# Gate matrix of a routed expert layer: two of four dense token tiles are written by indirect accumulating DMAs into zeroed memory instead of one-hot products, and the lookup of key numbers uses XOR and minimum

## The chip, the cores and the metric

One Trainium2 chip, one core of it. The metric is the device time of the whole program in microseconds (us), all of it one launch. The engines named below are TensorE (PE, and PEld for its weight loads), VectorE (DVE), ScalarE (ACT), GpSimd (POOL) and SyncE (SP), which issues most DMAs.

## The reference, cut to what matters

The program is one layer of a decoder for 1024 prompt tokens and 32 sample tokens. The change lies in its last part, PEER: every token picks, in each of 8 heads, 16 of 16384 one-neuron experts, and sums their outputs.

```python
def peer(h, lp):
    q = (xt @ lp['peer_wq']).reshape(M, PEER_HEADS, 2, PEER_QHALF).astype(jnp.float32)
    s = jnp.einsum('mhpd,hpnd->mhpn', q, lp['peer_keys'].astype(jnp.float32))
    s1, i1 = lax.top_k(s[:, :, 0], PEER_TOPK)        # 16 of 128 first keys
    s2, i2 = lax.top_k(s[:, :, 1], PEER_TOPK)        # 16 of 128 second keys
    cand = (s1[..., :, None] + s2[..., None, :]).reshape(M, PEER_HEADS, PEER_TOPK * PEER_TOPK)
    cidx = (i1[..., :, None] * PEER_NKEYS + i2[..., None, :]).reshape(M, PEER_HEADS, PEER_TOPK * PEER_TOPK)
    top, j = lax.top_k(cand, PEER_TOPK)
    idx = jnp.take_along_axis(cidx, j, axis=-1).reshape(M, PEER_HEADS * PEER_TOPK)
    wts = jax.nn.softmax(top, axis=-1).reshape(M, PEER_HEADS * PEER_TOPK)
    ...
        u = jnp.take(pu, ii, axis=0)
        act = jax.nn.gelu(jnp.einsum('md,mkd->mk', xx, u), approximate=False)
        vv = jnp.take(pv, ii, axis=0)
        return jnp.einsum('mk,mkd->md', (act * ww).astype(xx.dtype), vv)
```

A gate matrix G holds, for every expert and token, the sum of the weights `wts` with which that token picked that expert in its 8 heads, and zero elsewhere. With G the layer is `(gelu(x @ U^T) * G) @ V`, over all experts.

## The kernel before, in words

The program runs its stages one after the other, with all engines meeting at each stage's end: modulation, projection, GLA, RWKV (`rwkv`), merge, routes (`peer_routes`), experts (`peer_experts`).

Of the 8 prompt tiles of 128 tokens, 4 are "dense": they go through all 16384 experts by matmul, with G. The other 4 tiles (32 "units" of a tile and a head) and the samples gather their rows of `peer_u` and `peer_v` with indirect DMAs of POOL into a ring, and DVE does the dot products and sums.

**The routes stage** walks through slots r = 0 to 33. In slot r, PE computes the queries and key scores of the next slot: one dense route and one unit route (`q_b`, `s_b`), and in the eight slots r = 23 to 30 a sample route as well. Scores of unit and sample routes go to memory (`sc`, two buffers `sc_out`, stored by SP at L2197); ACT, which copies them out of PSUM at L2242, waits for the store before last. Scores of dense routes stay, and DVE picks: `Router.keys` finds the top 16 of both halves for route r, woven with `Router.pairs` for route r-1, which adds the 16x16 candidates, takes the top 16 of them, splits each position into two digits of 4 bits and looks up the key numbers that the digits stand for. That lookup is a table of 2x16x16: is the digit equal to the place (L2086), times the key number (L2090), summed (L2094).

From slot 9 on, DVE, PE and ACT also make G of the tile whose 8 routes are complete, in batches of 4 tokens: 32 batches a tile, 4 batches a slot, and the last tile's 32 batches all in slot 33. In a batch DVE builds two one-hot matrices (`route_AB`: one operation at L2309, four at L2315), PE multiplies them (L2405, 4 products of 128x128), and ACT copies the product to SBUF (L2283). Every 16 batches, half a tile (64 tokens by 16384 experts, 4 MB) is stored by SP in 4 DMAs of 1 MB (L2207), each run of which in memory is two experts of 64 tokens, 512 B. The stage ends when all stores have landed.

**The experts stage** loads, for each pair of expert tiles, `gt` from G in one DMA of 512 KB (L2491: 4 KB for each of 128 partitions). PE does the scores (L2777) and sums (L2787, L2797) of the dense tiles in a fixed order with the units. DVE also computes, with the same `Router`, the picks of 32 unit and 8 sample routes from the stored scores.

**The rwkv stage** has 8 passes (pairs of heads). In a pass SP stores and loads small tiles, in a fixed order. Towards the end of a pass it waits for the state (`S_ready`) before it stores it at L1291.

Of the kernel before, what the change touches and what calls it, by code (L numbers as in the profile page):

```python
# [28 lines left out]
P = 128  # L29
# [1088 lines left out]
def rwkv(nc, t, consts, ahead):  # L1118

    with ExitStack() as ctx:  # L1120
# [41 lines left out]
        S_in = s.sb("S_in", [P, NB, RH])  # L1162
        SEQ_STEP = RC + NT
# [72 lines left out]
        with nc.Block() as block:  # L1236
            @block.sync
            def _(sp):
# [18 lines left out]

                def store_shift(j):
# [13 lines left out]
                for j in range(PAIRS):  # L1272
# [29 lines left out]
                sp.wait_ge(out_stored, 16 * PAIRS)  # L1302

# [280 lines left out]
            def _(pool):  # L1584
                pool.wait_ge(consts_in, 16 * CONSTS)
# [425 lines left out]
OUTS = 2 * (DENSE - HELD)  # L2011
BATCH = 4
# [3 lines left out]
H_BATCHES = HALF // BATCH  # L2016


class Router:
# [5 lines left out]
    def __init__(self, s, iota):  # L2025
        self.iota = iota
        self.top, self.pos = s.sb("top", [P, 2, 2, TOP]), s.sb("pos", [P, 2, 2, TOP], U32)
        self.posf = s.sb("posf", [P, 2, TOP])
        self.cand = s.sb("cand", [P, TOP, TOP])
        self.best, self.j16, self.j2 = s.sb("best", [P, TOP]), s.sb("j16", [P, TOP], U32), s.sb("j2", [P, 2, TOP], U32)  # L2030
        self.jf = s.sb("jf", [P, 2, TOP])
        self.hot = s.sb("hot", [P, 2, TOP, TOP])
        self.sel = s.sb("sel", [P, 2, TOP])
        self.ex, self.z = s.sb("ex", [P, TOP]), s.sb("z", [P, 2])
        self.passed = s.sem("passed")

# [31 lines left out]
    def pairs(self, dve, ch, c, best_ready):  # L2068

        top, pos = self.top[:, c % 2, :, :], self.pos[:, c % 2, :, :]  # L2070
        dve.tensor_copy(self.posf[:, :, :], pos)
# [3 lines left out]
        for n in self.top16(dve, ch, n, self.cand[:, :, :].rearrange("p a b -> p (a b)"), self.best, self.j16):  # L2075
# [3 lines left out]
        dve.tensor_scalar(self.j2[:, 0, :], self.j16[:, :], 4, None, ALU.logical_shift_right)  # L2079
        n = ch.mark(dve.tensor_scalar(self.j2[:, 1, :], self.j16[:, :], TOP - 1, None, ALU.bitwise_and))  # L2080
# [882 lines left out]
```

## Time and profile before

| | us |
|---|---|
| median of 3 runs | 4757.34 (4755.2 to 4759.1) |
| the profiled execution's own time | 4751.29 |
| its span | 4749.5 |
| rwkv stage | about 1103 to 1910 |
| routes stage | about 2285 to 2851.6 |
| experts stage | 2851.6 to 4749.5 |

The profiled execution is 6.0 us below the median of the runs. Stage borders are the first DMA issues of SP in a stage. All other times below are inside the span, from its start. A matmul of f32 stands in the profile as two records.

### The profile page before, as it was taken

How to read it: one execution, taken by the hardware profiler on the slowest of the kernel's cores; microseconds unless marked ns; L12 is line 12 of the kernel's file. 1: busy time of each engine (PE TensorE's matmuls, PEld its weight loads, DVE VectorE, ACT ScalarE, POOL GpSimd, SP SyncE). 2: the span in 40 equal slices, each digit the busy share in tenths (PEclk: the TensorE clock that was granted, in tenths of full speed). 3: DMA queues.
4: the chain of work that ended last, by engine and by line, in shares of the span. 5: the costliest groups of instructions: out<-in, count | busy, mean ns of one | idle time of the engine just before them, and what ended most of it. 6: DMA issues, size and time to landing. Idle time of an engine off the chain costs nothing. (4 is left out here: it accounts for less than half of the span.)

```text
span 4749.5 us, 80414 instructions
## 1 busy us (share of the span) xinstructions
PE 4266.7 (90%) x30920; PEld 2936.1 (62%) x30920; DVE 3175.0 (67%) x6832; ACT 1038.4 (22%) x2187; POOL 1535.5 (32%) x1284
## 2 busy tenths in 40 slices
PE   7999999885888888999788859999999999999990
PEld 6999999564777777564688854444444444444430
DVE  4232232455666664113499776999999999999998
ACT  2000000333554453002134340111110111111101
POOL 0000000000222221000000005777777777777776
PEclk9999999677999999999899989999999999999995
DMA  5432223222201100412313239999999999999998
GB/s 208 166 111 99 90 93 126 92 84 70 87 27 37 36 27 15 165 63 88 123 55 94 85 110 389 397 413 397 400 419 414 397 404 419 401 398 419 410 381 314
DMA packets 350540, 1012.29 MB, mean 213 GB/s; under 512 B 39085, under 2 KB 122989, under 8 KB 344697
## 3 DMA queue, kind: packets, MB, share of 16 engines
q0 software_dynamic: 156672, 570.49, 30.2%
q1 hardware_dynamic: 193528, 437.24, 25.2%
q8 instruction: 217, 3.56, 0.3%
q14 instruction: 123, 1.00, 0.1%
HBM read 903.69 MB, written 103.92 MB: 212 GB/s over the span
## 5 line engine op out<-in xcount | busy, mean ns | idle before, releaser
L2544 POOL DMA_INDIRECT peer_ring<-in_peer_u,peer_idx x544 | 678.6, 1247 | 1284.7 <-DVE peer_idx L2652 994.1
L2777 PE MATMUL peer_s_b<-dense_hT_d,peer_ut 128*128 128x512 f32 x2048 | 901.5, 593 | 24.7 <-DMA peer_ut<-in_peer_ut 24.7
L2550 POOL DMA_INDIRECT peer_ring<-in_peer_v,peer_idx x544 | 699.4, 1286 | 192.1 <-issue 159.1
L2777 PEld LDWEIGHTS peer_s_b<-dense_hT_d,peer_ut 128*128 128x128 f32 x2048 | 389.9, 190 | 515.6 <-issue 490.7
L2667 DVE SCALAR_TENSOR_TENSOR peer_acc<-peer_ring,peer_coef,peer_acc 128x1024 f32<-128x1024 f32 x534 | 661.4, 1281 | 0.9
L2708 DVE CUSTOM_DVE_ANT_0 peer_ring<-peer_ring,peer_h 128x1024 f32<-128x1024 f32 x544 | 649.1, 1210 | 1.8 <-DVE peer_acc L2672 1.0
L1598 POOL TENSOR_TENSOR rw_An<-rw_abT,rwc_rw_join 128x256 f32<-128x256 f32 x160 | 134.6, 847 | 1587.3 <-DVE rw_abT L1511 1266.2
L57 PE MATMUL proj_acc<-proj_hT_high,proj_w_low 128*128 128x352 f32 x1584 | 513.9, 324 | 16.5 <-DVEq L420 16.4
L58 PE MATMUL proj_acc<-proj_hT_low,proj_w_high 128*128 128x352 f32 x1584 | 508.6, 321 | 0.0
L59 PE MATMUL proj_acc<-proj_hT_high,proj_w_high 128*128 128x352 f32 x1584 | 508.3, 321 | 0.0
L2797 PE MATMUL peer_v_b<-peer_vt,peer_mix 128*128 128x512 f32 x1024 | 462.1, 594 | 3.5 <-DVE peer_acc_d L2624 3.5
L2787 PE MATMUL peer_held<-peer_vt,peer_mix 128*128 128x512 f32 x1024 | 460.3, 592 | 0.0
L50 DVE TENSOR_SCALAR proj_masked<-front_w 128x1024 uint32<-128x1024 uint32 x66 | 45.8, 694 | 509.5 <-PE proj_acc L59 508.6
L2797 PEld LDWEIGHTS peer_v_b<-peer_vt,peer_mix 128*128 128x128 f32 x1024 | 195.0, 191 | 250.0 <-issue 244.9
L2787 PEld LDWEIGHTS peer_held<-peer_vt,peer_mix 128*128 128x128 f32 x1024 | 194.6, 190 | 244.9 <-issue 244.9
L57 PEld LDWEIGHTS proj_acc<-proj_hT_high,proj_w_low 128*128 128x128 f32 x1584 | 297.9, 188 | 30.7 <-issue 26.9
L2562 ACT ACTIVATE peer_gelu<-peer_s_b 128x512 f32<-128x512 f32 x128 | 76.5, 598 | 1098.6 <-PE peer_s_b L2777 1098.4
L58 PEld LDWEIGHTS proj_acc<-proj_hT_low,proj_w_high 128*128 128x128 f32 x1584 | 298.5, 188 | 0.0
L59 PEld LDWEIGHTS proj_acc<-proj_hT_high,proj_w_high 128*128 128x128 f32 x1584 | 297.6, 188 | 0.0
L1545 DVE TENSOR_TENSOR rw_T<-rw_T,rw_t_b 128x256 f32<-128x256 f32 x256 | 105.6, 419 | 172.0 <-PE rw_t_b L1714 169.2
L2405 PE MATMUL route_g_b<-route_AB 128*128 128x128 f32 x1024 | 148.8, 295 | 69.8 <-DVE route_AB L2315 55.4
L394 ACT COPY proj_o<-proj_acc 128x352 f32<-128x352 f32 x66 | 30.0, 454 | 748.4 <-PE proj_acc L59 748.4
(417 smaller groups left out, 6766.3 us busy)
## 6 DMA issues: line engine op xcount, KB each, us to landing
peer_ut<-in_peer_ut SPq DMA_DIRECT2D x128, 512.0 KB, 11.4
peer_vt<-in_peer_v SPq DMA_DIRECT2D x128, 512.0 KB, 12.2
pT<-proj_o SPq DMA_DIRECT2D x66, 528.0 KB, 3.0
front_w<-in_w_in SPq DMA_DIRECT2D x66, 512.0 KB, 3.9
G<-route_G SPq DMA_DIRECT2D x32, 1024.0 KB, 9.3
peer_gt<-G SPq DMA_DIRECT2D x64, 512.0 KB, 12.3
ahead_room<-in_w_ada SPq DMA_DIRECT2D x16, 1024.0 KB, 6.2
peer_ring<-in_peer_u,peer_idx POOLq DMA_INDIRECT x544, 10.6
```

Source lines behind the costliest of these rows:

```text
L57: pe.matmul(out, w[1], x[0], start=start, stop=False)
L58: pe.matmul(out, w[0], x[1], start=False, stop=False)
L59: return pe.matmul(out, w[0], x[0], start=False, stop=stop)
L1598: pool.tensor_tensor(An[:, place % 3, 0:n, :], abT[q][:, 0:n, :], join[:, l, :].unsqueeze(1).broadcast_to([P, n, RC]), ALU.mult).then_inc( ...
L2405: last = pe.matmul(g_b[:, b % 2, c * KEYS:(c + 1) * KEYS], AB[:, b % HOTS, 1, c, :], AB[:, b % HOTS, 0, c, :], start=True, stop=True)
L2544: pool.indirect_dma_start(out=ring[:, k, :], out_offset=None, in_=t["peer_u"], in_offset=bass.IndirectOffsetOnAxis(ap=idx[U % 2][:, k:k + ...
L2550: pool.indirect_dma_start(out=ring[:, k, :], out_offset=None, in_=t["peer_v"], in_offset=bass.IndirectOffsetOnAxis(ap=idx[U % 2][:, k:k + ...
L2667: dve.scalar_tensor_tensor(out=to, in0=ring[:, k, :], scalar=coef[:, k:k + 1], in1=to, op0=ALU.mult, op1=ALU.add).then_inc(v_used, 1)
L2708: dve.tensor_tensor_reduce(ring[:, k, :], ring[:, k, :], h[:, tile % 2, :], 1.0, 0.0, ALU.mult, ALU.add, dots[:, k:k + 1]).then_inc(u_used, 1)
L2777: last = pe.matmul(s_b[:, n % 2, :], ut[:, n % UT, k, :], hT_d[:, k, :], start=(k == 0), stop=(k == KD - 1))
L2787: pe.matmul(held[:, o, :], mix[:, part % 2, e, tokens], vt[:, part % 2, e, cols], start=(n == 0), stop=(n == EXPERT_TILES - 1))
L2797: last = pe.matmul(v_b[:, m % 2, :], mix[:, part % 2, e, tokens], vt[:, part % 2, e, cols], start=(e == 0), stop=(e == PART - 1))
```

## The change

1. G is laid out as expert tile, expert, token: `[128, 128, 512]`. For the dense tiles 0 and 1 (`SCATTERED = 2`) nothing is built: the columns 0 to 255 of G are zeroed in memory in the rwkv stage, in 8 DMAs of 2 MB (one a pass), and in the routes stage DVE computes for each of the 16 routes (`LOOSE`) the place of each picked weight in G. POOL then issues 16 indirect DMAs a route, each of 128 single numbers (one a token), which add into G. POOL waits for a route's 16 DMAs to land before it starts the same tile's next route, since two heads may pick the same expert.
2. Batches of one-hot products remain for tiles 2 and 3: slots 25 to 32, and slot 33 for the last tile. Their half tiles are stored in runs of 64 tokens of one expert, 256 B; a half is 4 MB as before.
3. `gt` is loaded as 2 runs of 2 KB for each partition.
4. In `Router.pairs` the positions are OR-ed with 256 times their place (`named`), the digits shifted by 8 and XOR-ed with it (`apart`); the one entry whose place is equal stays below 256, so a minimum gives the key number. One 512-wide operation and a cast less, for all 72 routes.

```diff
+        zeros = s.sb("zeros", [P, SCATTERED * P])
+                def zero_gates(j):
+                    rows = slice(j * KEYS // PAIRS, (j + 1) * KEYS // PAIRS)
+                    sp.dma_start(t["G"][rows, :, 0:SCATTERED * P].rearrange("k p c -> p k c"),
+                                 zeros[:, :].unsqueeze(1).broadcast_to([P, KEYS // PAIRS, SCATTERED * P])).then_inc(gates_zeroed, 16)
...
                         load_first(j + 2)
+                    if j == 0:
+                        sp.wait_ge(zeros_ready, 1)
+                    zero_gates(j)
                     sp.wait_ge(S_ready, (j + 1) * (C - 1))
...
+                pool.memset(zeros[:, :], 0.0).then_inc(zeros_ready, 1)
...
-        dve.tensor_copy(self.posf[:, :, :], pos)
+        dve.tensor_tensor(self.named[:, :, :], pos, self.rank[:, :].unsqueeze(1).broadcast_to([P, 2, TOP]), ALU.bitwise_or)
...
-        n = ch.mark(dve.tensor_copy(self.jf[:, :, :], self.j2[:, :, :]))
+        n = ch.mark(dve.tensor_tensor(self.apart[:, :, :, :], self.j2[:, :, :].unsqueeze(3).broadcast_to([P, 2, TOP, TOP]),
+                                      self.named[:, :, :].unsqueeze(2).broadcast_to([P, 2, TOP, TOP]), ALU.bitwise_xor))
...
-        n = ch.mark(dve.tensor_tensor(self.hot[:, :, :, :], self.jf[:, :, :].unsqueeze(3).broadcast_to([P, 2, TOP, TOP]),
-                                      self.iota[:, 0:TOP].unsqueeze(1).unsqueeze(1).broadcast_to([P, 2, TOP, TOP]), ALU.is_equal))
...
-        n = ch.mark(dve.tensor_tensor(self.hot[:, :, :, :], self.hot[:, :, :, :],
-                                      self.posf[:, :, :].unsqueeze(2).broadcast_to([P, 2, TOP, TOP]), ALU.mult))
...
-        n = ch.mark(dve.tensor_reduce(self.sel[:, :, :], self.hot[:, :, :, :], AX.X, ALU.add))
+        n = ch.mark(dve.tensor_reduce(self.sel[:, :, :], self.apart[:, :, :, :], AX.X, ALU.min))
...
         def batches(r):
 
+            r -= LOOSE
             if r <= HEADS:
                 return range(0)
-            if r <= ROUTES:
+            if r <= ROUTES - LOOSE:
                 return range((r - HEADS - 1) * BATCHES // HEADS, (r - HEADS) * BATCHES // HEADS)
-            return range((DENSE - 1) * BATCHES, DENSE * BATCHES)
+            return range((DENSE - SCATTERED - 1) * BATCHES, (DENSE - SCATTERED) * BATCHES)
...
-                                sp.dma_start(t["G"][pairs, :, half, :].rearrange("g p x -> p g x"),
-                                             G[:, half % 2, keys4, :].rearrange("p (g e) c -> p g (e c)", e=2)).then_inc(g_stored[half % 2], 16)
+                                sp.dma_start(t["G"][keys4, :, c0:c0 + HALF].rearrange("k p c -> p k c"),
+                                             G[:, half % 2, keys4, :]).then_inc(g_stored[half % 2], 16)
...
+                for n in range(SCATTERED):
+                    sp.wait_ge(gates_added[n], 16 * TOP * HEADS)
+
+            @block.gpsimd
+            def _(pool):
+                for r in range(LOOSE):
+                    tile, head = divmod(r, HEADS)
+                    pool.wait_ge(gate_ready, r + 1)
+                    if head:
+                        pool.wait_ge(gates_added[tile], 16 * TOP * head)
+                    for k in range(TOP):
+                        pool.sem_inc(issued, 1)
+                        pool.indirect_dma_start(
+                            out=gates, out_offset=bass.IndirectOffsetOnAxis(ap=place[:, r, k:k + 1], axis=0),
+                            in_=gate[:, r, k:k + 1], in_offset=None, compute_op=ALU.add).then_inc(gates_added[tile], 16)
...
+                    if 0 < r <= LOOSE:
+                        ch.link(dve.scalar_tensor_tensor(out=named[:, :], in0=r_.sel[:, 0, :], scalar=float(KEYS),
+                                                         in1=r_.sel[:, 1, :], op0=ALU.mult, op1=ALU.add))
+                        dve.tensor_scalar(place[:, r - 1, :], named[:, :], float(ND), tokens[:, tile:tile + 1],
+                                          ALU.mult, ALU.add)
```

On DVE, the end of a slot between 9 and 16 before the change, from the lookup to the next slot's first pick:

```order
L2086 TENSOR_TENSOR route_hot<-route_jf,route_iota 128x512
L2051 MAX_INDEX route_pos<-route_top,route_sc 128x8
L2090 TENSOR_TENSOR route_hot<-route_hot,route_posf 128x512
L2094 TENSOR_REDUCE route_sel<-route_hot 128x32
L2303 COPY route_picks<-route_sel 128x2x16
L2309 TENSOR_TENSOR route_AB<-route_iota,route_picksT 128x512
L2315 TENSOR_SCALAR route_AB<-route_iota,route_picksT 128x128 x4
...
L2104 RECIPROCAL route_z<-route_z 128x1
L2105 TENSOR_SCALAR route_picks<-route_ex,route_z 128x16
L2048 MAX route_top<-route_sc 128x8
```

The same place after the change, where the pair L2309 and L2315, which stood four times, is gone, and the place of the weights in G is computed:

```order
L2104 TENSOR_TENSOR route_apart<-route_j,route_named 128x512
L2069 MAX route_top<-route_sc 128x8
L2108 TENSOR_REDUCE route_sel<-route_apart 128x32
L2072 MAX_INDEX route_pos<-route_top,route_sc 128x8
L2341 SCALAR_TENSOR_TENSOR route_expert<-route_sel 128x16
L2343 TENSOR_SCALAR route_place<-route_expert,route_tokens 128x16
L2118 RECIPROCAL route_z<-route_z 128x1
L2119 TENSOR_SCALAR route_gate<-route_ex,route_z 128x16
L2069 MAX route_top<-route_sc 128x8
```

One-hot work stands there only from slot 25 on. The second place is SP's queue of the routes stage, from the middle to its end; `sc` rows are the stores of scores, `route_hb` the loads of tokens, G the half tiles. Before:

```order
L2197 DMA sc<-route_sc_out 128x256 x4
L2207 DMA G<-route_G 128x16x128 x4
L2178 DMA route_hb<-h 128x1024 x2
L2197 DMA sc<-route_sc_out 128x256 x5
L2207 DMA G<-route_G 128x16x128 x4
L2197 DMA sc<-route_sc_out 128x256 x8
L2207 DMA G<-route_G 128x16x128 x4
L2197 DMA sc<-route_sc_out 128x256 x6
L2207 DMA G<-route_G 128x16x128 x12
```

After:

```order
L2219 DMA sc<-route_sc_out 128x256 x4
L2199 DMA route_hb<-h 128x1024 x2
L2219 DMA sc<-route_sc_out 128x256 x13
L2229 DMA G<-route_G 128x32x64 x4
L2219 DMA sc<-route_sc_out 128x256 x6
L2229 DMA G<-route_G 128x32x64 x12
```

Of the five half stores that had score stores behind them in this queue, one is left (after slot 28); the last three halves (12 DMAs) end the queue in both. POOL had no instruction in the routes stage and now has the 256 indirect DMAs; in the rwkv stage it has one memset ahead of its first work.

## Rows read from the trace of the kernel before

**Rows 1.** Windows: bounds, length; PE, PEld, DVE, ACT, POOL busy (records); clock; DMA share; GB/s

```profile
2335.30:2394.90 59.60, 57.48 (x513) 57.05 (x511) 54.07 (x252) 14.67 (x46) 0.00 (x0) 1.00 0.10 35
2394.90:2600.20 205.30, 178.75 (x1478) 168.83 (x1478) 199.19 (x784) 85.40 (x147) 0.00 (x0) 1.00 0.28 82
2600.20:2777.00 176.80, 146.90 (x1205) 144.75 (x1206) 141.05 (x545) 62.72 (x114) 0.00 (x0) 0.91 0.21 61
2777.00:2834.40 57.40, 38.89 (x271) 32.55 (x270) 52.57 (x163) 35.96 (x36) 0.00 (x0) 1.00 0.52 147
2900.00:4571.00 1671.00, 1671.00 (x3895) 739.72 (x3894) 1579.69 (x3099) 208.83 (x326) 1234.46 (x972) 1.00 1.01 407
```

**Rows 2.** Windows of two single slots, without and with batches

```profile
2335.30:2343.36 8.06, 8.06 (x75) 8.06 (x74) 7.69 (x37) 1.79 (x6) 0.00 (x0) 1.00 0.06 18
2482.64:2497.21 14.57, 12.93 (x111) 12.53 (x112) 14.20 (x57) 6.60 (x12) 0.00 (x0) 1.00 0.03 11
```

**Rows 3.** Groups of DVE in the routes stage: busy, mean ns of one, idle before

```profile
L2309 DVE TENSOR_TENSOR route_AB<-route_iota,route_picksT 128x512 f32<-128x512 f32 x128 | 87.7, 685 | 3.3 <-ACT route_picksT L2269 2.5
L2090 DVE TENSOR_TENSOR route_hot<-route_hot,route_posf 128x512 f32<-128x512 f32 x32 | 21.5, 672 | 0.0
L2105 DVE TENSOR_SCALAR route_picks<-route_ex,route_z 128x16 f32<-128x16 f32 x32 | 7.5, 235 | 1.1
```

**Rows 4.** Timeline of PE: start, length, instructions, [idle before, releaser]

```profile
2658.99 3.75 PE L2405 MATMUL route_g_b<-route_AB 128*128 128x128 f32 x16 [6.29 <-ACT route_G L2283]
2662.53 4.76 PE L2357 MATMUL route_q_b<-dense_hT_d,route_wq 128*128 128x128 f32 x32
2739.96 3.74 PE L2357 MATMUL route_q_b<-route_hT_g,route_wq 128*128 128x128 f32 x32
2743.53 0.61 PE L2367 MATMUL route_s_b<-route_keys,route_qT 128*128 128x128 f32 x4
2743.98 3.74 PE L2357 MATMUL route_q_b<-route_hT_s,route_wq 128*128 128x128 f32 x32
2750.30 2.02 PE L2405 MATMUL route_g_b<-route_AB 128*128 128x128 f32 x16 [0.35 <-ACT route_G L2283]
```

**Rows 5.** Timeline of ACT, the waits behind the two stores in the sample slots

```profile
2657.27 0.37 ACT L2242 COPY route_sc_out<-route_s_b 128x256 f32<-128x256 f32 x1 [6.39 <-DMA sc<-route_sc_out]
2730.29 0.37 ACT L2242 COPY route_sc_out<-route_s_b 128x256 f32<-128x256 f32 x1 [5.91 <-DMA sc<-route_sc_out]
```

**Rows 6.** Timeline of SP's DMA issues at the routes stage's last store

```profile
2834.35 9.64 SPq L2207 DMA_DIRECT2D G<-route_G  x4
2851.57 0.34 SPq L2480 DMA_DIRECT2D peer_sc<-sc  x1
```

**Rows 7.** DMA queues, 2837:2847 (share of 16 engines) and 4690:4710

```profile
DMA packets 5564, 2.82 MB, mean 282 GB/s; under 512 B 48, under 2 KB 5564, under 8 KB 5564
...
q1 hardware_dynamic: 5564, 2.82, 100.8%
...
DMA packets 2305, 8.40 MB, mean 420 GB/s; under 512 B 256, under 2 KB 256, under 8 KB 2304
```

**Rows 8.** POOL's indirect DMAs: timeline, groups of the page (DVE's longest too), landing of L2544

```profile
2883.62 0.94 POOL L2544 DMA_INDIRECT peer_ring<-in_peer_u,peer_idx  x1 [0.30 <-issue]
...
3004.44 1.99 POOL L2544 DMA_INDIRECT peer_ring<-in_peer_u,peer_idx  x1 [0.30 <-issue]
...
L2550 POOL DMA_INDIRECT peer_ring<-in_peer_v,peer_idx x544 | 699.4, 1286 | 192.1 <-issue 159.1
L2708 DVE CUSTOM_DVE_ANT_0 peer_ring<-peer_ring,peer_h 128x1024 f32<-128x1024 f32 x544 | 649.1, 1210 | 1.8 <-DVE peer_acc L2672 1.0
...
DMA to landing us min/median/max: 4.9/10.6/24.3
```

**Rows 9.** Timeline of SP in a pass of the rwkv stage

```profile
1203.46 0.43 SPq L1245 DMA_DIRECT2D rw_w2a<-in_w2a  x1
1241.15 1.16 SPq L1291 DMA_DIRECT2D out_new_rw_p<-rw_S  x2
```

**Rows 10.** Timeline of DVE, its last wait for PE's side in the experts stage

```profile
4571.06 0.69 DVE L2615 TENSOR_TENSOR peer_mix<-peer_gelu,peer_gt 128x512 f32<-128x512 f32 x1 [2.66 <-ACT peer_gelu L2562]
```

More of the change, by code:

```diff
@@ L2011 @@
 OUTS = 2 * (DENSE - HELD)
+SCATTERED = 2
 BATCH = 4
@@ L2016 @@
 H_BATCHES = HALF // BATCH
+RANK = 256
 class Router:
@@ L2132, in peer_routes @@
         G = s.sb("G", [P, 2, KEYS, HALF])
+        LOOSE = SCATTERED * HEADS
+        tokens, named = s.sb("tokens", [P, SCATTERED]), s.sb("expert", [P, TOP])
+        place, gate = s.sb("place", [P, LOOSE, TOP], U32), s.sb("gate", [P, LOOSE, TOP])
+        gates = t["G"].rearrange("k p (c o) -> (k p c) o", o=1)
         r_ = Router(s, iota)
@@ L2140, in peer_routes @@
         g_stored = [s.sem(f"g_stored{n}") for n in range(2)]
+        gate_ready, issued, tokens_in = s.sem("gate_ready"), s.sem("issued"), s.sem("tokens_in")
+        gates_added = [s.sem(f"gates_added{n}") for n in range(SCATTERED)]
         h_in, sc_stored = [s.sem(f"h_in{n}") for n in range(2)], [s.sem(f"sc_stored{n}") for n in range(2)]
@@ L2154, in batches @@
         def batches(r):
+            r -= LOOSE
             if r <= HEADS:
                 return range(0)
-            if r <= ROUTES:
+            if r <= ROUTES - LOOSE:
                 return range((r - HEADS - 1) * BATCHES // HEADS, (r - HEADS) * BATCHES // HEADS)
-            return range((DENSE - 1) * BATCHES, DENSE * BATCHES)
+            return range((DENSE - SCATTERED - 1) * BATCHES, (DENSE - SCATTERED) * BATCHES)
         first_slots = [r for r in range(ROUTES + 2) for b in batches(r) if b % BATCHES == 0]
-        assert len(first_slots) == DENSE and all(b % BATCHES == 0 for r in first_slots for b in batches(r)[:1])
+        assert len(first_slots) == DENSE - SCATTERED and all(b % BATCHES == 0 for r in first_slots for b in batches(r)[:1])
         def turn_slot(k):
@@ L2299, in _ @@
                     weave(*streams)
-                    if 0 < r <= ROUTES:
-                        if h == 0 and tile >= 2:
-                            dve.wait_ge(p_turned, tile - 1)
+                    if r == 1:
+                        dve.wait_ge(tokens_in, 16)
+                    if 0 < r <= LOOSE:
[3 more added lines that the diff above has]
+                                          ALU.mult, ALU.add)
+                    elif 0 < r <= ROUTES:
                         ch.link(dve.tensor_copy(picks[:, tile % 2, 0:2, cols], r_.sel[:, :, :]))
@@ L2319, in _ @@
                         dve.wait_ge(ex_ready, r)
-                        r_.weights(dve, ch, picks[:, tile % 2, 2, cols])
-                        if h == HEADS - 1:
+                        r_.weights(dve, ch, gate[:, r - 1, :] if r <= LOOSE else picks[:, tile % 2, 2, cols])
+                        if r <= LOOSE:
+                            dve.sem_inc(gate_ready, 1)
+                        elif h == HEADS - 1:
                             dve.sem_inc(picked, 1)
@@ L2893, in masks @@
         "rw_heads": same_head,
+        "tokens": s[:, None] + P * np.arange(SCATTERED)[None],
     }
```

36 lines of the change are left out of this document (19 added, 17 removed).

## The prediction, made before the changed kernel ran

> **What bounds the kernel now.** I read the windows by stage first, then single slots, then the timelines of the engines that wait. The stage to read is the routes stage. Its slots 2 to 8 have no one-hot work: in 59.60 us for 7 slots (8.51 a slot) PE is busy for 57.48 us and DVE for 54.07 us [rows 1]. The single slot shows the same: 8.06 us, PE busy all of it, DVE 7.69 us [rows 2]. PE sets the pace there: a query takes 3.57 us (2739.96 to 2743.53) and with its scores 4.02 us (2739.96 to 2743.98) [rows 4], and two routes make 8.04 us. Slots 9 to 22 with 4 batches each take 205.30 us for 14, which is 14.66 a slot. DVE is busy for 199.19 us of it and PE for 178.75 us [rows 1]; in the single slot it is 14.20 and 12.93 of 14.57 us [rows 2]. So DVE is the bound there. In slots 23 to 32 (176.80 us) PE has a third route and DVE is busy for 141.05 us only [rows 1]. PE is the bound, with gaps: it stands for 6.29 us for ACT's copy of G [rows 4], because ACT stands for 6.39 us for a store of scores [rows 5], which is queued behind 4 MB of G on SP. Slot 33 (57.40 us) is DVE's, 52.57 us busy [rows 1]; then the last half tile is stored, 2834.35 to 2851.57, 17.2 us [rows 6].
>
> The experts stage is PE's: 1671.00 us busy of 1671.00 [rows 1]. Only its end is DVE's, which waits for PE's side the last time at 4571.06 [rows 10].
>
> **Part 1, slots 9 to 22: one-hot batches gone.** DVE's operations overlap in part, so I don't add durations but compare slots. Without batches a slot is what slots 2 to 8 are, if DVE stays under PE's 8.04 us. DVE's 7.69 us [rows 2] lose 0.67 (one operation like L2090) and gain the place of the weights, about 0.24 by L2105's duration [rows 3]: 7.3 us. Should XOR on integers take twice the 0.67 us, it is 7.9 us and still just hidden under PE. So 14 slots at 8.51 us make 119.2 us in place of 205.3: **86.1 us less**. This work has PE as its new bound, not DVE.
>
> **Part 2, slots 23 to 32.** Slots 23 and 24 lose their batches. They are PE's, and 32 records of one-hot products at a query's rate are 3.57 us: 7.2 us less for both. The store of a half tile after slot 24 is gone, and with it the stall of 6.3 us in slot 25. Right behind that stall the next 16 records took 3.75 us where 2.02 is usual, and the query 4.76 in place of 3.74 [rows 4]; that is 2.7 us more. In this stretch the granted clock is 0.91 and in the stretch ahead of it 1.00 [rows 1], so PE had dropped from its 2.4 GHz level after it had stood. Together **16.2 us less**. Slots 25 to 32 keep their batches, the sample routes and one stall (after slot 28).
>
> **Part 3, rows of 256 B.** During the last store the queues are full: 5564 packets in 10 us at a share of 100.8% on 16 engines are 29.0 ns for one of 512 B, while packets of 4 KB run at 420 GB/s, 26.2 bytes a ns for an engine [rows 7]. So 19.5 ns of the 29.0 are bytes and 9.5 are the packet. A packet of 256 B is then 19.3 ns (estimate from these two), and a half tile with 1024 packets an engine 19.7 us in place of 14.8: 4.9 us more. Bounds: nothing (bytes alone count), and 14.8 us more (a small packet costs what a 512 B one does). I take 4.9, since packets of both sizes fit the two-part cost. It is exposed twice: in the stall after slot 28 (ACT stood 5.91 us there, [rows 5], now about 10.8) and at the stage's end. **9.8 us more**. The stores of the other two halves hide under slots 29 to 33. The Trainium skill, DMA: Bandwidth & Descriptors, Specifications, says that transfers under 512 B are read, modified and written, so not at line rate; nothing in this trace has a full queue of such packets. By that rule this term would be nearer its upper bound, 29.6 us.
>
> **Part 4, zeroing in the rwkv stage.** 8 DMAs of 2 MB in 1 KB rows: 128 rows an engine at 39 + 9.5 ns are 6.2 us a DMA (estimate, same way). SP issues it behind L1245 at 1203.5 and has nothing to issue until 1241.15, 37 us later [rows 9]; the loads ahead of it are issued already. Cost 0; without that cover 6.2 us a pass, 50 us in all. Bounds: 0 to 50; I take 0, because the gap is six times the DMA. The memset of 256 columns lies ahead of POOL's first work, under the loads.
>
> **Part 5, POOL's 256 indirect DMAs.** They start when the first route's weights are ready, at 2335.9, and by parts 1 to 3 the stage would end at 2851.6 - 86.1 - 16.2 + 9.8 = 2759.1. So 423 us are there for 256 issues and 16 landings. An issue of POOL takes 0.94 us and 0.30 to the next one, 1.24 us, when nothing holds it up; over all of them L2550 has a mean of 1.29 + 0.30 = 1.59 us, and some issues take 1.99 + 0.30 = 2.3 us [rows 8]. The trace has no accumulating DMA and none of single numbers. Landing: the quickest of 512 KB takes 4.9 us from issue [rows 8], of which 1.25 us are bytes at 420 GB/s and 1.24 the issue; 2.4 us are left, and with a read ahead of the write I take 3. The sum is 256 x 1.24 + 16 x 2.4 = 356 us at the low end, 256 x 2.3 + 48 = 637 us at the high end. I take 1.35 us an issue, near the low end: 128 addresses are handled as before, the queues are empty in this stage (share 0.28 and 0.21, [rows 1]) while the experts stage keeps them full at 1.01, and DVE's operations here last 0.69 us at most (L2309, [rows 3]) where the experts stage has 544 of 1.21 us (L2708, [rows 8]). That is 394 us, done at 2730, 29 us ahead of the stage's end: hidden. Every 0.1 us more an issue is 25.6 us more, and 1.46 us uses up the cover.
>
> For this term the Trainium skill, SBUF — State Buffer, Door 1's box on the DVE blocking DMA, says that POOL cannot write descriptors while DVE runs an operation that takes both ports. This trace agrees in so far as POOL's issues go from 0.94 to 1.99 us in a stretch where DVE is busy [rows 8], but the full queues could do it as well.
>
> **Part 6, experts stage.** PE has no gap, so 0.7 us less on DVE for each of 40 routes brings nothing, but for the last sample route, whose lookup stands behind DVE's last wait for PE's side [rows 10]: 0.7 us less. `gt` in 2 KB packets: 256 of them cost 9.5 ns more per 128 added ones, 0.08 us a load on 16 engines, 5 us over 64 loads, in queues that are at a share of 1.01 [rows 1]. PE does not wait for any of them, so I take 0, with 5 us as the upper bound.
>
> **Sum** against the profiled execution (4751.3): -86.1 - 16.2 + 9.8 - 0.7 = -93.2, so 4658.1. The runs' median lies 6.0 us above that execution: **4664**.
>
> **Rivals.**
> - A, the forecast: PE's pace in slots 2 to 24, POOL hidden. 4664, with 4648 to 4680 for the terms' own ranges (POOL's left out). Chance 0.50.
> - B, POOL ends last, but before the old end. With the mean of the experts stage, 1.59 us an issue, it is 407 + 48 = 455 us, 32 us past the cover: 4696; in general 4664 to 4755. For it: DVE is nearly always busy here, and an addition may need more descriptors than a copy. Against: empty queues. Chance 0.26.
> - C, POOL ends so late that the kernel is slower. This one mechanism decides from (2851.6 - 2335.9 - 48) / 256 = 1.83 us an issue on; at 2.3 us it ends 214 us past the cover: 4878. For it: single issues of 2.3 us exist. Against: the mean is 1.59 in the worse stage. Chance 0.11.
> - D, rows of 256 B cost as much as rows of 512 B: 29.6 in place of 9.8 us, 4684. By the skill's rule above it would come out so. Chance 0.09.
> - E, the full queues of the experts stage tip over, or zeroing is not hidden: 5 to 50 us, 4669 to 4714. Chance 0.04.
>
> **The numbers.** The likeliest is A, 4664. The range is 4648 to 4735: it leaves out C, the upper part of B and a little below A, together about 0.19. A measurement of this kernel tells 0.2%, 9.5 us, from no change. Slower by more: C, 0.11; within 0.2%: the far end of B, 0.03; faster: the rest, 0.86.
>
> **What would show it.** Right: slots 9 to 22 at about 8.5 us with PE busy throughout; no wait for ACT's G copy in slot 25, one of 10 to 11 us in slot 29; the last G store at about 22 us to the stage's end; POOL's last indirect DMA before 2740; the experts stage as long as before (1898 us); the rwkv stage too. Wrong: SP at the stage's end waiting for POOL's DMAs; issues over 1.46 us; DVE busy all of an 8 us slot; PE waiting in the experts stage.

## The result and the profile after

| | before | after |
|---|---|---|
| median of 10 runs each, us | 4756.6 (4752.84 to 4769.85) | 4776.92 (4769.04 to 4795.65) |
| ratio | | 1.0046, 95% interval 1.0034 to 1.0059 |
| the profiled execution's own time, us | 4751.29 | 4795.65 |
| its span, us | 4749.5 | 4793.9 |
| SP's first issue of routes to its first of experts, us | 565.3 | 579.1 |

The changed kernel is 0.46% slower, about 20 us more; 4664 us were forecast, and 4648 to 4735 as the range. It went by rival C, which had a chance of 0.11. Its profiled execution was the slowest of its ten, so what is read below is lengths of stages and single durations, not the total.

Windows of the kernel after (bounds, length; PE, PEld, DVE, ACT, POOL busy with records; clock; DMA share; GB/s): slots 2 to 8, 9 to 22, 23 to 32, slot 33, and the time from the last half tile's landing to the start of the experts stage.

```profile
2356.60:2416.00 59.40, 58.24 (x522) 58.00 (x521) 50.68 (x245) 14.66 (x46) 47.25 (x30) 1.00 0.32 35
2416.00:2532.70 116.70, 115.54 (x1035) 115.30 (x1034) 99.33 (x484) 28.25 (x91) 89.01 (x58) 1.00 0.32 36
2532.70:2697.90 165.20, 134.97 (x1128) 132.65 (x1127) 121.61 (x485) 53.04 (x104) 126.81 (x81) 0.93 0.37 40
2697.90:2754.40 56.50, 40.71 (x269) 34.92 (x267) 52.65 (x163) 35.17 (x36) 41.42 (x25) 0.94 0.83 150
2779.40:2886.90 107.50, 0.00 (x0) 0.00 (x0) 0.00 (x0) 0.00 (x0) 79.85 (x52) 0.50 0.22 0
```

Beside [rows 1], slots 2 to 8 are as long as before (59.40 and 59.60 us), slots 9 to 22 fell from 205.30 to 116.70 us, slots 23 to 32 from 176.80 to 165.20, slot 33 is the same. PE is busy for 115.54 of 116.70 us in slots 9 to 22, so it is the bound there, as forecast. All the forecast gain came: 100.2 us in slots 9 to 32, where 97.4 were forecast. It is lost in the last row: for 107.50 us only POOL does anything, and the queues are at a share of 0.22 and move next to no bytes.

The waits of SP's queue in the routes stage (engine, line, what it waited for: us in total, times, longest):

```profile
SPq L2219 <- ACT route_sc_out L2279: 310.8, 38, 29.6
SPq L2237 <- DMA G<-route_gate,route_place: 107.5, 1, 107.5
...
SPq L2235 <- DMA G<-route_G: 7.2, 1, 7.2
```

SP waits 107.5 us at L2237, the wait for the added weights at the end of the stage. The group of POOL's indirect DMAs on the page after, and the timeline of POOL in slots 4 and 5, beside the last store and at the stage's end (start, length, instruction, [idle before, releaser]):

```profile
L2248 POOL DMA_INDIRECT G<-route_gate,route_place x256 | 403.5, 1576 | 590.2 <-DVEq L2365 467.6
```

```profile
2377.21 1.55 POOL L2248 DMA_INDIRECT G<-route_gate,route_place  x1 [0.30 <-issue]
2379.06 1.79 POOL L2248 DMA_INDIRECT G<-route_gate,route_place  x1 [0.30 <-issue]
...
2765.87 1.55 POOL L2248 DMA_INDIRECT G<-route_gate,route_place  x1 [0.30 <-issue]
...
2847.51 1.55 POOL L2248 DMA_INDIRECT G<-route_gate,route_place  x1 [0.30 <-issue]
2851.39 1.55 POOL L2248 DMA_INDIRECT G<-route_gate,route_place  x1 [2.33 <-issue]
...
2880.62 1.55 POOL L2248 DMA_INDIRECT G<-route_gate,route_place  x1 [0.30 <-issue]
2882.47 1.55 POOL L2248 DMA_INDIRECT G<-route_gate,route_place  x1 [0.30 <-issue]
```

An issue takes 1.55 us, 1.58 in the mean, with 0.30 to the next, where the gather in [rows 8] takes 0.94. It is 1.55 at 2377, where DVE is busy for 50.68 of 59.40 us, 1.55 at 2765, where the last store keeps the queues at a share of 0.93, and 1.55 at 2880, where DVE stands and the queues are at 0.22. So neither a busy DVE nor full queues are what makes it long. DVE adds a little: single issues are longer (1.79 at 2379), and all that lies above 1.547 us comes to 7.5 of the 403.5 us. Before a tile's next route POOL stands for 2.2 to 2.3 us in 10 of 14 places (2851.39 is one), the landing, which is some 1.9 us above the usual 0.30. SP's last half tiles, and its first issue of the experts stage:

```profile
2700.52 70.19 SPq L2229 DMA_DIRECT2D G<-route_G  x12
```

```profile
2886.98 0.33 SPq L2525 DMA_DIRECT2D peer_sc<-sc  x1
```

The last half tile is issued by 2770.7 and with SP's wait of 7.2 us landed by about 2779; without POOL the stage would have ended there. POOL's first issue is at 2357.99, and from there to 2886.98 it is 529 us for 256 DMAs: 403.5 of issues, 78 of gaps (0.30 each), 33 that the 14 waits for a landing have above 0.30, 12 of six pauses inside routes (1.9 to 4.2 us each), and 3 for the last to land. What makes the six pauses is open. The forecast gave 394, with a cover of 423. The excess over the cover is 106 us, and 4664 + 106 = 4770, near the 4777 measured.

### The profile page after: what moved, and what is told of

The parts are those of the page before. It is cut to its first block and busy times, and to the rows that moved or that the text cites. A ratio compares the mean times of both kernels' runs of the same rounds, so it can differ in the third digit from the quotient of the medians.

```text
span 4793.9 us, 79252 instructions
## 1 busy us (share of the span) xinstructions
PE 4212.3 (88%) x30402; PEld 2886.8 (60%) x30402; DVE 3020.2 (63%) x6386; ACT 971.6 (20%) x2121; POOL 1939.9 (40%) x1541
## 5 line engine op out<-in xcount | busy, mean ns | idle before, releaser
L2712 DVE SCALAR_TENSOR_TENSOR peer_acc<-peer_ring,peer_coef,peer_acc 128x1024 f32<-128x1024 f32 x534 | 663.1, 1283 | 10.0 <-DMA peer_ring<-in_peer_v,peer_idx 9.0
L2753 DVE CUSTOM_DVE_ANT_0 peer_ring<-peer_ring,peer_h 128x1024 f32<-128x1024 f32 x544 | 651.5, 1215 | 1.3 <-DVE peer_acc L2717 1.0
L2248 POOL DMA_INDIRECT G<-route_gate,route_place x256 | 403.5, 1576 | 590.2 <-DVEq L2365 467.6
```

Source lines behind the costliest of these rows:

```text
L2248: pool.indirect_dma_start(out=gates, out_offset=bass.IndirectOffsetOnAxis(ap=place[:, r, k:k + 1], axis=0), in_=gate[:, r, k:k + 1], in_of ...
L2712: dve.scalar_tensor_tensor(out=to, in0=ring[:, k, :], scalar=coef[:, k:k + 1], in1=to, op0=ALU.mult, op1=ALU.add).then_inc(v_used, 1)
L2753: dve.tensor_tensor_reduce(ring[:, k, :], ring[:, k, :], h[:, tile % 2, :], 1.0, 0.0, ALU.mult, ALU.add, dots[:, k:k + 1]).then_inc(u_used, 1)
```

## Experiments

All ratios are to the kernel before, run on the same chip, with 95% intervals. The stages of each profiled execution, by SP's first issue of a stage (the last column runs to the span's end), in us:

| | up to rwkv | rwkv | merge | routes | experts |
|---|---|---|---|---|---|
| before | 1103.4 | 806.7 | 376.3 | 565.3 | 1897.9 |
| after | 1115.0 | 815.3 | 377.6 | 579.1 | 1906.9 |
| lookup_only | 1103.8 | 801.3 | 377.7 | 555.1 | 1907.0 |
| half_weights | 1104.9 | 807.6 | 378.0 | 466.5 | 1905.0 |
| half_again | 1120.6 | 815.5 | 377.6 | 466.8 | 1899.3 |
| half_zeros_twice | 1107.0 | 817.5 | 375.7 | 467.3 | 1905.4 |
| half_4k_loads | 1114.2 | 807.6 | 375.6 | 469.2 | 1897.0 |
| plain_write | 1105.8 | 811.6 | 377.6 | 469.6 | 1898.0 |
| one_tile | 1103.8 | 803.7 | 375.8 | 523.5 | 1897.5 |
| two_in_turn | 1116.2 | 805.1 | 377.6 | 547.8 | 1898.3 |
| tile_and_half | 1114.8 | 807.4 | 375.9 | 536.4 | 1901.4 |
| turn_first_plain | 1121.9 | 811.5 | 378.0 | 540.7 | 1904.2 |

The first column, in which no kernel differs in anything, spreads over 18 us. What a profiled execution is worth in the total is therefore uncertain by that much. The routes column is much steadier: half_weights and its repeat agree there within 0.3 us.

**half_weights: is POOL the bound, and what would the rest have been?**

```
+ADDED = TOP // 2
...
-                        pool.wait_ge(gates_added[tile], 16 * TOP * head)
-                    for k in range(TOP):
+                        pool.wait_ge(gates_added[tile], 16 * ADDED * head)
+                    for k in range(ADDED):
```

> Leaves out half of the scattered weights: POOL issues 8 indirect DMAs a route in place of 16 (128 in all). All else is the changed kernel. Theory S (POOL's scatter alone sets the end of the routes stage, at 1.85 us an issue and 2 us a landing): 128 issues and 16 landings are 269 us, far under the 423 us of cover, so the stage ends with the last half tile's store, about 112 us before POOL ended (2886.98 - 2775): 4776.9 - 112 = 4665, range 4655 to 4675, and the last G store is what SP waits for. Rival R (other parts of the change cost as well: zeroing, rows of 256 B, loads of 2 KB runs, XOR on integers): 4680 or more, with the rwkv or experts stage longer than before in the trace. Rival Q (the scattered packets slow PE's path): slots 2 to 22 under 8.4 us.

Measured: 4669.75 us (4663.8 to 4685.82), ratio 0.9821 (0.9803 to 0.984), against 4665 expected. The last DMA of POOL starts at 2610.6, long before the stage ends, and in slots 2 to 22 the slots are as long as in the kernel after, 8.04 us for most of them, with half as many scattered packets (rival Q falls). The routes stage is 112.6 us shorter than in the kernel after, as expected from theory S. So with POOL out of the way the rest of the change gives 85 us by the ratio (89 by the medians), and POOL alone turns that into a loss. The end of its routes stage, windows from PE's last product to SP's next stage:

```profile
2733.90:2757.00 23.10, 0.05 (x1) 0.00 (x0) 0.00 (x0) 1.01 (x1) 0.00 (x0) 0.59 0.81 182
```

The last half tile takes 23.1 us from PE's last product (copy, store, landing). Before, it was 18.3 us: by PE's timeline the last product ended at 2833.28, 24.69 us ahead of the first matmul of the experts stage at 2857.97, and the stage ended at 2851.57 [rows 6].

**plain_write: what makes an issue long?**

```
-                            in_=gate[:, r, k:k + 1], in_offset=None, compute_op=ALU.add).then_inc(gates_added[tile], 16)
+                            in_=gate[:, r, k:k + 1], in_offset=None).then_inc(gates_added[tile], 16)
```

> The 256 indirect DMAs write in place of adding (a later head overwrites where two heads pick the same expert, so weights are lost). Theory A (reading and adding in memory is what makes an issue 1.55 us in place of the gather's 0.94): issues of 0.94, 1.24 us with the gap, 318 us and 32 us of landings, hidden: 4665. Theory D (the direction or the single numbers do it): issues stay 1.55 us, and the time 4777.

Measured: 4668.68 us (4664.36 to 4687.35), ratio 0.9822 (0.9799 to 0.9845). The group, then POOL beside a store of half a tile with DVE idle (2634.93), and beside the last stores together with the DVE operation of that moment:

```profile
L2248 POOL DMA_INDIRECT G<-route_gate,route_place x256 | 264.7, 1034 | 588.0 <-DVEq L2365 468.5
```

```profile
2634.93 0.96 POOL L2248 DMA_INDIRECT G<-route_gate,route_place  x1 [0.30 <-issue]
...
2727.20 0.69 DVE L2352 TENSOR_TENSOR route_AB<-route_iota,route_picksT 128x512 f32<-128x512 f32 x1
2727.40 1.32 POOL L2248 DMA_INDIRECT G<-route_gate,route_place  x1 [0.30 <-issue]
```

```profile
2630.00:2637.00 7.00, 0.00 (x0) 0.00 (x0) 0.00 (x0) 0.00 (x0) 5.47 (x6) 0.71 0.94 208
```

The median issue is 0.958 us against 1.547 with the addition (shortest to longest 0.952 to 1.597). The many of 1.32 us near the end are not the stores' doing: from 2630 to 2637 a store keeps the queues at a share of 0.94, no engine but POOL works, and an issue takes 0.95 to 0.96. They are DVE's: 39 issues start well inside L2352, the 512-wide one-hot operation (0.1 us or more after its start and 0.15 or more before its end), and all of them end 0.83 us after it does. The direction and the single numbers cost next to nothing (0.958 beside the gather's 0.94). The addition costs 0.59 us an issue where nothing else holds it, 151 us over 256; in the sums of the issues it is 139 us (403.5 and 264.7), since the plain writes meet more of DVE's one-hot work. So the price is the addition's, as theory A has it. What POOL spends it on, the reading and adding in memory that A names or more descriptors to write, is not shown.

**two_in_turn: the landings**

```
-                for r in range(LOOSE):
+                for r in (0, 1, 2, 8, 3, 9, 4, 10, 5, 11, 6, 12, 7, 13, 14, 15):
```

> POOL takes the routes in the order 0, 1, 2, 8, 3, 9, 4, 10, 5, 11, 6, 12, 7, 13, 14, 15, so that 12 of the 16 waits for a route's DMAs to land lie behind the other tile's route. Same number of DMAs. If POOL is the bound and such a wait costs 1.9 us (a gap of 2.22 in place of 0.30): 12 x 1.93 = 23 us less, 4754. If the gap between routes has another cause (POOL's own queue), 4777.

Measured: 4746.8 us (4737.93 to 4752.38), ratio 0.9972 (0.996 to 0.9984), 30 us under the kernel after where 23 were expected. Only 4 gaps over 0.5 us are left (2.51, 2.50, 2.23 and 2.31 us); the routes stage fell from 579.1 to 547.8 us. The expectation counted 12 waits out of 16 as freed. There are 14 (each tile's first route waits for nothing), and the order frees 10 of them; two of these were of over 4 us, and together they stood 24 us above the usual gaps. That this is near the 23 expected is luck. The six pauses inside routes of the kernel after are gone too, another 12 us, which the expectation did not have; the issues took 3 us more. The order of the same 256 DMAs decides on which side of the kernel before the change comes out.

**one_tile: half the scatter**

```
-SCATTERED = 2
+SCATTERED = 1
...
-                        ch.link(dve.tensor_copy(picks[:, tile % 2, 0:2, cols], r_.sel[:, :, :]))
+                        if h == 0 and tile >= SCATTERED + 2:
+                            dve.wait_ge(p_turned, tile - SCATTERED - 1)
+                        ch.link(dve.tensor_copy(picks[:, (tile - SCATTERED) % 2, 0:2, cols], r_.sel[:, :, :]))
...
```

> One scattered tile (tile 0) in place of two; tiles 1 to 3 by one-hot batches from slot 17 on. Theory S: POOL has 128 issues, 269 us from 2336 on, hidden. Slots 9 to 16 go from 14.66 to about 8.45 us (49.7 less than before), the lookup takes 0.67 us off the 6 DVE-bound slots 17 to 22 (4 less); the stores of rows of 256 B cost 5 us more each where they are exposed, after slots 24 and 28 and at the end (15 more). 4756.6 - 49.7 - 4 + 15 = 4718, range 4705 to 4735: faster than both kernels. Rival R: not faster than before, 4750 or more, since zeroing and the new layout stay.

Measured: 4722.81 us (4706.46 to 4738.62), ratio 0.9928 (0.9911 to 0.9946), 34 us less than before, where 4718 was expected. It beats both kernels, and of the versions that keep every weight it has the lowest median. POOL is done at 2599, 208 us ahead of the stage's end. Slots 18 to 22 show what one-hot work with the new lookup costs:

```profile
2473.70:2543.30 69.60, 63.10 (x528) 60.14 (x528) 67.61 (x271) 30.49 (x53) 53.28 (x34) 1.00 0.52 81
```

That is 13.92 us a slot, DVE busy for 67.61 of 69.60 us, against 14.66 before.

**tile_and_half: does an issue's time go with its addresses?**

```
+LOOSE_TOKENS = (P, P // 2)
...
-                            out=gates, out_offset=bass.IndirectOffsetOnAxis(ap=place[:, r, k:k + 1], axis=0),
-                            in_=gate[:, r, k:k + 1], in_offset=None, compute_op=ALU.add).then_inc(gates_added[tile], 16)
+                            out=gates, out_offset=bass.IndirectOffsetOnAxis(ap=place[0:n, r, k:k + 1], axis=0),
+                            in_=gate[0:n, r, k:k + 1], in_offset=None, compute_op=ALU.add).then_inc(gates_added[tile], 16)
...
```

`n` is 128 tokens for tile 0 and 64 for tile 1; the parts left out move the one-hot batches and take POOL's routes in the order of two_in_turn.

> Tile 0 scattered, and tokens 0 to 63 of tile 1 (indirect DMAs of 64 partitions); tokens 64 to 127 of tile 1 by 16 one-hot batches in slots 17 to 24 (2 a slot), tiles 2 and 3 as before; POOL takes the routes in turn as in two_in_turn. Theory P (an issue's time goes with its addresses, so 64 cost about 0.78 us + 0.30): POOL needs 128 x 1.85 + 128 x 1.08 + 8 = 383 us, done by 2720, hidden; against one_tile's 4722.8, slots 17 to 22 fall from 13.84 to about 10.5 us (20 less), slots 23 and 24 by 5, and one stall behind a half tile's store goes (10): 4688, range 4680 to 4700, the fastest correct version. Theory F (the time is the issue's, whatever its addresses): 256 x 1.85 + 8 = 482 us, POOL ends the stage at about 2820, 4738.

Measured: 4733.26 us (4729.65 to 4738.98), ratio 0.9944 (0.9928 to 0.996). Theory P fell; F gave 4738. POOL at the last route:

```profile
2801.71 1.42 POOL L2255 DMA_INDIRECT G<-route_gate,route_place  x1 [5.77 <-issue]
2803.43 1.42 POOL L2255 DMA_INDIRECT G<-route_gate,route_place  x1 [0.30 <-issue]
```

64 addresses take 1.42 us where 128 take 1.55: halving them saves 0.13 us, so the issue's time is nearly all its own. SP waits 26.4 us for POOL at the end. Half a tile more brought nothing: one_tile, without it, has 0.9928 of the kernel before and this 0.9944, with intervals that overlap.

**turn_first_plain: is the price additive?** The edit against two_in_turn:

```
-                            in_=gate[:, r, k:k + 1], in_offset=None, compute_op=ALU.add).then_inc(gates_added[tile], 16)
+                            in_=gate[:, r, k:k + 1], in_offset=None, compute_op=ALU.add if head else ALU.bypass).then_inc(gates_added[tile], 16)
```

> two_in_turn, where the first head of each tile (32 of the 256 DMAs) writes in place of adding, since nothing but zeros is there yet. If adding costs 0.59 us an issue (1.547 against 0.958) and POOL is the bound, 32 x 0.59 = 19 us less than two_in_turn's 4746.8: 4728, range 4722 to 4734. If plain writes were quick only because all of them were plain: 4747.

Measured: 4741.36 us (4733.82 to 4757.98), ratio 0.9964 (0.9951 to 0.9976): 5 us under two_in_turn in the medians, with intervals that overlap. The expected 4728 did not come, and the time alone can't tell 4741 from 4747. The trace can: plain writes are quick beside adding ones too. The two plain routes take 24.4 and 20.4 us up to the next route's first issue, in place of 32.8 and 29.9, together 17.9 less (0.9 of the 19 expected went into the first landing wait, 3.40 us in place of 2.51). But the whole from POOL's first issue to the stage's end is only 10.8 us shorter (486.2 against 497.0). Later landing waits grew, from 2.50 to 4.77 us and from 2.23 to 4.42, and the usual adding issue was 1.56 us in place of 1.547; that accounts for the other 7 us. So the price is additive at the issues themselves. Why the waits grew is open.

**lookup_only: the XOR lookup on its own**, which is point 4 of the change put into the kernel before; its core:

```
-        n = ch.mark(dve.tensor_tensor(self.hot[:, :, :, :], self.hot[:, :, :, :],
-                                      self.posf[:, :, :].unsqueeze(2).broadcast_to([P, 2, TOP, TOP]), ALU.mult))
...
-        n = ch.mark(dve.tensor_reduce(self.sel[:, :, :], self.hot[:, :, :, :], AX.X, ALU.add))
+        n = ch.mark(dve.tensor_reduce(self.sel[:, :, :], self.apart[:, :, :, :], AX.X, ALU.min))
```

> The kernel before with the new lookup alone (OR, XOR, minimum), nothing scattered, nothing zeroed, the old layout of G. Theory S's reading of DVE: slots 9 to 22 are DVE's, each loses one 512-wide operation of 0.67 us, so 14 x 0.67 = 9.4 us less, and 0.7 us less at the end of the experts stage: 0.9979 of the kernel before, 4748 beside 4758.7. Rival (XOR on 32-bit integers takes twice the time of the comparison): no change, 1.000.

Measured: 4745.69 us (4739.37 to 4756.6), ratio 0.9976 (0.9964 to 0.9988), 11 us less by the ratio where 10 were expected. DVE's groups in its routes stage:

```profile
L2090 DVE TENSOR_TENSOR route_apart<-route_j,route_named 128x512 uint32<-128x512 uint32 x32 | 21.8, 682 | 0.0
L2094 DVE TENSOR_REDUCE route_sel<-route_apart 128x32 f32<-128x512 uint32 x32 | 21.4, 669 | 0.0
```

XOR on 512 integers takes 0.682 us, as the multiplication in [rows 3] with 0.672, and the minimum 0.669. Its routes stage is 10.2 us shorter: in slots 9 to 22, where DVE is the bound, the lookup is a gain by itself.

**half_again, half_zeros_twice, half_4k_loads: is there another cost outside the routes stage?** In half_weights the routes stage was 98.8 us shorter than before, the median only 89 us (85 by the ratio). half_again is the same kernel; the edits of the other two, to half_weights:

```
+                    sp.dma_start(t["G"][rows, :, ND - SCATTERED * P:ND].rearrange("k p c -> p k c"),
+                                 zeros[:, :].unsqueeze(1).broadcast_to([P, KEYS // PAIRS, SCATTERED * P])).then_inc(gates_zeroed, 16)
```

```
-                        sp.dma_start(gt[:, n // 2 % 2, :, :],
-                                     t["G"][n:n + 2].rearrange("e p c -> p e c")).then_inc(gt_in[n // 2 % 2], 16)
+                        sp.dma_start(gt[:, n // 2 % 2, :, :].rearrange("p e c -> p (e c)"),
+                                     t["G"][n:n + 2].rearrange("e (p q) c -> (e p) (q c)", q=2)).then_inc(gt_in[n // 2 % 2], 16)
```

> half_weights once more (8 indirect DMAs a route, half of the weights left out), as the measure for the two runs beside it. Its routes stage was 98.8 us shorter than before (466.5 against 565.3 us), its median only 89 us lower. If the rest is noise between runs, 0.9792 of the kernel before may come out now (4757.8 - 99); if the zeroing or the 2 KB loads cost something outside the routes stage, 0.982 again, 4670.

> half_weights with 16 zeroing DMAs of 2 MB in place of 8 (the second of a pass goes to columns 256 to 511, which the half tiles overwrite later); half of the weights are left out as there. Part 4 of the prediction (zeroing lies in a gap of 37 us of SP and of the queues): the same as half_again, 1.000 of it. Rival: if the 8 DMAs cost 6 to 10 us of the time, 8 more cost as much again, 1.0013 to 1.002 of half_again and a longer rwkv stage.

> half_weights with gt loaded in runs of 4 KB for each partition, the same bytes in another arrangement (the numbers then stand at wrong places; half of the weights are left out as there too). Part 6 of the prediction (loads of 2 KB runs cost nothing): the same as half_again. Its upper bound: 5 us less, 0.999. If the whole rest lies here, 8 us less, 0.998 of half_again, and DVE's waits for ring DMAs at the end gone.

Measured: half_again 4664.22 us, 0.9809 (0.9787 to 0.983); half_zeros_twice 4667.03 us, 0.9807 (0.9786 to 0.9829); half_4k_loads 4669.07 us, 0.9823 (0.9801 to 0.9845). Twice the zeroing changes nothing that these runs can tell, and loads of 4 KB runs bring nothing back. The ratio of half_again lies between the two values expected for it. So a few us between the stage's gain and the median's remain without a place; the intervals of about 10 us to either side don't settle whether they exist. In the profile SP issues the zeroing where it was expected to, ahead of a wait of 37 us. SP of the kernel after in a pass, where [rows 9] stand before:

```profile
1215.08 0.43 SPq L1247 DMA_DIRECT2D rw_w2a<-in_w2a  x1
1215.56 0.43 SPq L1263 DMA_DIRECT2D G<-rw_zeros  x1
1252.78 1.16 SPq L1302 DMA_DIRECT2D out_new_rw_p<-rw_S  x2
```

## Why the prediction was wrong, point by point

- **Part 1 (86.1 us less in slots 9 to 22): right.** 205.30 to 116.70 us is 88.6. Most slots are 8.04 us, and in every eight slots two take 8.91 and 10.34. The seven slots 2 to 8, from which 8.51 was taken, hold both of these; slots 9 to 22 hold three in fourteen, so their mean is 8.34. DVE has 99.33 of 116.70 us, 7.1 a slot where 7.3 was worked out.
- **Part 2 with the stall of Part 3 (16.2 less, 4.9 more): right.** 176.80 to 165.20 us is 11.6 less, 11.3 was forecast. Slot 25 has no wait for ACT's copy of G, and in slot 29 stands the one that was foreseen at 10 to 11 us. PE and, behind the store, ACT:

```profile
2653.50 3.75 PE L2450 MATMUL route_g_b<-route_AB 128*128 128x128 f32 x16 [11.95 <-ACT route_G L2320]
```

```profile
2651.78 0.37 ACT L2279 COPY route_sc_out<-route_s_b 128x256 f32<-128x256 f32 x1 [12.06 <-DMA sc<-route_sc_out]
```

  It was 10.56 us in half_weights and 11.95 here, against 6.29 in [rows 4].
- **Part 3 (rows of 256 B, 4.9 us more at the end): right.** 23.1 against 18.3 us is 4.8 more in half_weights. During the last store of the kernel after (2757 to 2767), the queues of plain DMAs read:

```profile
DMA packets 8543, 2.04 MB, mean 204 GB/s; under 512 B 8542, under 2 KB 8542, under 8 KB 8542
...
q1 hardware_dynamic: 7966, 2.03, 93.0%
```

  That is 16 engines x 10 us x 0.93 / 7966 = 18.7 ns for a packet of 256 B; the estimate was 19.3. The prediction's "packets of both sizes fit the two-part cost" was no test, since two sizes always fit two unknowns; this third size is one. Rival D falls with it. The Trainium skill, DMA: Bandwidth & Descriptors, Specifications, asks for at least 512 B for line rate, and the trace agrees for the smaller one: 256 B in 18.7 ns are 13.7 bytes a ns where packets of 4 KB ran at 26.2 [rows 7]. It does not agree that 512 B is enough: those in 29.0 ns are 17.7 bytes a ns, and the measurement decides. A packet of 256 B is cheaper than one of 512 B, so the cost was the extra packets and no more.
- **Part 4 (zeroing, 0): no cost found.** Doubling it left the time where it was. A cost of a few us isn't excluded: the rwkv stage is 8.6 us longer in the profiled execution after, against the sign given for being right. Over the table it is 803.7 to 815.5 us in the nine executions with 8 zeroing DMAs, 817.5 in the one with 16, and 806.7 and 801.3 in the two that zero nothing, so the two groups overlap.
- **Part 5 (POOL, 394 us, hidden): wrong, and this is the step that failed.** The landings come to the 48 us forecast in part by luck: 14 waits and the last landing, not 16, make 36 us, and the six pauses, which the prediction had no term for, make the other 12. What failed is "1.35 us an issue, near the low end": an issue with its gap cost 1.88 us in the mean. The forecast was 0.53 us an issue too low, 136 us in all, which is the whole miss of 529 against 394. The reasons given for 1.35 were that 128 addresses are handled as in the gather, the queues are empty and DVE's operations short. The first is true of plain writes (0.958 us) and not of additions (1.547), the other two are true and hardly matter to the addition. The trace had no addition at all, and I placed it at the price of the nearest row of another kind. The prediction also named L2708 as DVE's longest operation there (1.21 us); L2667, with 534 of 1.28 us, is longer, and what either does to POOL stands in the last section. The threshold of rival C was right: from 1.83 us an issue, with 48 us of landings, the kernel is slower; from the first weights to the stage's end it is now 529 us, where it was 515.7 (2851.6 - 2335.9), and the routes stage is 13.8 us longer.
- **Part 6 (experts stage, nothing): right, as far as can be seen.** PE's last scores end 1732.8 us into the stage, 1732.5 before. The stage is 9.0 us longer in the profiled execution after, at its end, where DVE waits for rows of `peer_v`:

```profile
DVE peer_acc L2712 <- DMA peer_ring<-in_peer_v,peer_idx: 9.0, 17, 1.0
```

  A wait of 8.0 us and the same length stand in the execution of lookup_only, which has the old layout of G, and neither in one_tile, which has the new one (0.3 and 1897.5 us). So the layout does not decide it; what does is open.

The sum without POOL's excess, 93.2 us less or 0.9804 of the kernel before, lies inside the intervals of half_weights (just) and half_again.

## What to carry to other kernels

Work that is moved to an idle engine needs its price taken from the same operation. Where the trace has no such operation, all prices of that engine's nearest operations are the range, and with hundreds of repeats half a microsecond decides. Here the cover allowed 1.46 us an issue and the range was 1.24 to 2.3, so this term outweighed all the others. Offload only as much as the cover holds: one tile gave 34 us, two lost 20. Where waits for landings stand between dependent groups, take two independent groups in turn; that was 30 us here for one line.

## What the runs showed of the hardware

- An indirect DMA that adds took POOL 1.547 us, one that writes the same 128 numbers 0.958, and the gather of 128 rows of 4 KB 0.94.
- The addition also makes more packets. POOL's queue in the kernel after and in plain_write, in the same 100 us (2400 to 2500; packets, MB, share of 16 engines):

```profile
q0 software_dynamic: 7200, 0.03, 22.2%
```

```profile
q0 software_dynamic: 2272, 0.04, 1.7%
```

  The same row over whole executions, of the kernel before, the kernel after and plain_write:

```profile
q0 software_dynamic: 156672, 570.49, 30.2%
```

```profile
q0 software_dynamic: 193536, 570.64, 32.2%
```

```profile
q0 software_dynamic: 164864, 570.64, 30.8%
```

  So the addition has 36864 / 256 = 144 packets a DMA, and the plain write 8192 / 256 = 32. In tile_and_half (185344 packets) a DMA of 64 addresses comes to 80. The number of packets alone does not set the issue's time: 64 fewer (144 to 80) save 0.13 us, 112 fewer (144 to 32) save 0.59.
- Of an adding issue, 0.13 us hangs on the second 64 addresses (1.42 and 1.55 us). Whether fewer issues with more addresses each would be cheaper was not tried.
- DVE holds up an issue of POOL that starts inside certain of its operations. Pairs from the timelines of DVE and POOL of the kernel after, an operation of DVE and the gather that starts inside it or beside its start:

```profile
4257.56 1.20 DVE L2753 CUSTOM_DVE_ANT_0 peer_ring<-peer_ring,peer_h 128x1024 f32<-128x1024 f32 x1
4257.91 1.66 POOL L2595 DMA_INDIRECT peer_ring<-in_peer_v,peer_idx  x1 [1.14 <-DVE peer_dots L2753]
...
4283.57 1.28 DVE L2712 SCALAR_TENSOR_TENSOR peer_acc<-peer_ring,peer_coef,peer_acc 128x1024 f32<-128x1024 f32 x1
4283.81 1.86 POOL L2589 DMA_INDIRECT peer_ring<-in_peer_u,peer_idx  x1 [1.99 <-DVE peer_acc L2710]
...
4733.05 0.94 POOL L2589 DMA_INDIRECT peer_ring<-in_peer_u,peer_idx  x1 [0.30 <-issue]
4733.10 1.23 DVE L2806 TENSOR_TENSOR peer_vt<-peer_vt 128x1024 f32<-128x1024 f32 x1
4734.24 1.22 DVE L2753 CUSTOM_DVE_ANT_0 peer_ring<-peer_ring,peer_h 128x1024 f32<-128x1024 f32 x1
4734.30 1.98 POOL L2589 DMA_INDIRECT peer_ring<-in_peer_u,peer_idx  x1 [0.30 <-issue]
```

  DVE's operation at 4257.56 ends at 4258.76 and the gather at 4259.57, 0.81 us later; for the second pair it is 4284.85 and 4285.67, 0.82 us. All 344 gathers of the kernel after that start well inside an L2753 end 0.81 to 0.83 us after it, and so do 178 of the 195 that start well inside an L2712. A gather alone takes 0.94 us. So both operations, each with two operands of 128x1024 in SBUF, make POOL stand for their rest; in the kernel before L2708 and L2667 do the same. That is what the prediction had left open: gathers of 0.94 and of 1.99 us stand side by side in equally full queues, and DVE makes the difference. Gathers that start inside L2108 (a TENSOR_REDUCE) or L2669 (which reads one operand from PSUM) take 0.94 us in all 50 cases.
- Where DVE and POOL start within 0.1 us of each other, one of them is first: beside L2712 it is POOL in 185 of 192 cases (0.94 us), beside L2753 DVE in 100 of 106 (1.9 us and more). The Trainium skill, SBUF — State Buffer, Who interferes with whom, has POOL stand for the whole of a DVE instruction that holds the ports they share, if that one was first; the trace agrees, with 0.94 us at 4733.05 and 1.98 at 4734.30. It shows no such wait of DVE for POOL: L2712 takes 1.28 us in the median whether a gather was first or not, and the measurement decides.
- The scatter was hardly touched by this. An adding issue that starts well inside L2104 ends 1.42 us after it (7 cases), single issues take up to 2.19 us, and all of it comes to 7.5 of 403.5 us, since DVE's operations here last 0.3 to 0.7 us and an issue alone 1.547.
